# Alternating the weight pieces of two output chunks, and taking layer norm's sums in two parts

## The chip, the cores and the metric

The kernel runs on one core of a Trainium2 chip. The metric is the device time of one execution in microseconds (us); less is better. A core has five engines that run their own instruction streams and wait for each other by semaphores: TensorE (PE), VectorE (DVE), ScalarE (ACT), GpSimd (POOL) and SyncE (SP, which here only starts DMAs).

## The reference

One call computes two blocks of a network on a sequence of T = 256 positions with 2048 channels, all in float32. The first block is a mixer (gated linear attention, FFT mixing, long convolution, short convolution), cross attention and a gated feed-forward layer. The second is a Conformer layer with a causal convolution and then a layer of differential attention. The change lies in the Conformer layer:

```python
def _layer_norm(x, g, b):
    mu = jnp.mean(xf, axis=-1, keepdims=True)
    xc = xf - mu
    y = xc * lax.rsqrt(jnp.mean(xc * xc, axis=-1, keepdims=True) + EPS)
    return y * g + b

def _conformer_layer(x, norm_g, w_in, dw_w, dw_b, ln_g, ln_b, w_out):
    h = _rms_norm(x, norm_g)
    a, b, z = jnp.split(h @ w_in, 3, axis=-1)           # 2048 columns each
    y = a * jax.nn.sigmoid(b)
    y = _depthwise_causal_conv(y, dw_w, dw_b)           # 31 taps
    y = jax.nn.silu(_layer_norm(y, ln_g, ln_b))
    y = y * jax.nn.silu(z)
    return x + y @ w_out
```

The mean and the variance of the layer norm go over all 2048 channels, so no channel can be normalised before the convolution of the last one is done.

## The kernel before, in words

**Matmuls in parts.** A float32 product is made from three passes over rounded parts: each operand is split into a rounded first part (hi) and the remainder (lo), and PE sums hi·hi, hi·lo and lo·hi. For weights, ACT writes the rounding (`WHI`), and DVE or POOL writes the remainder (`WLO = RAW - WHI`). For the activations of the output projection, the tiles are `Chi` and `Clo`.

**Chunks, pieces, halves.** Every weight matrix is cut into chunks of 512 columns (the list `chunks`, filled by `plan`). The ones that matter here are `("cz", 0..3)`, the gate z; `("co", 0..3)`, the output projection; and `("dk", 0)` behind them. A chunk has 2048 rows in four pieces of 512 rows. A piece is one DMA of 1 MB into one of four `RAW` buffers, and is used as two halves of 256 rows. A half is 12 matmuls of 512 columns on PE: 2 row tiles of 128 x 2 halves of the sequence x 3 passes. `WHI` and `WLO` hold four halves. Every chunk sums in a pair of PSUM banks, even and odd chunks in different pairs. The halves of all chunks form one long line, which every engine walks through in the same order.

**Order of the other work.** Whatever is not a weight half is a step in the table `behind`, keyed by (chunk, half). Each engine's program has the same loop: at half h, prepare weights up to half `ahead(h)`, which is h + 3; then do the steps behind that half that concern it; PE does its matmuls instead of the preparation. `put` and `conv_put` write this table by hand; `conv_put` counts slots, eight per chunk, so that slot 88 is half 0 of `("cz", 3)` and slot 95 its half 7. An engine works strictly in its order. A WHI rounding at half h + 3 waits until PE has used half h - 1.

**The convolution.** DVE runs 31 taps per channel tile, two tiles together, for eight pairs q = 0..7, as `scalar_tensor_tensor` into PSUM (the first tap by ACT); then it subtracts a provisional mean (`centre`) into `CV`. ACT squares (`SQ`). POOL adds up the pairs but for the last into `SUM` and `SSQ`, between its weight remainders; it makes all the remainders of this stretch (`POOL_LO`).

**Layer norm and the tail.** `stats` on PE (line 715) multiplies a matrix of ones with SUM, the last CV tiles, SSQ and the last SQ tiles, one column at a time: 16 narrow matmuls, which the trace shows as 32. DVE makes mean and variance out of them (line 1633), POOL the inverse root, and ACT and DVE scale an identity matrix by each (`DIAG`). `stats_spread` (line 728, the step `statsT`) multiplies ones with the diagonals, so that mean and inverse deviation stand in all partitions. Then, pair by pair, the functions `tail` (lines 1126 and 1646) run a chain over two engines: DVE normalises (two operations on `CV`), ACT applies SiLU into a PSUM bank, DVE multiplies with the gate `ZT`, ACT rounds to `Chi`, DVE takes the remainder to `Clo`. PE needs one pair for each half of the first output chunk.

**The gate.** ACT evicts each cz chunk to `TB` with SiLU, PE transposes it (`zT`) and ACT copies it to `ZT`.

Of the kernel before, what the change touches and what calls it, by code (L numbers as in the profile page):

```python
# [14 lines left out]
P = 128  # L15
# [153 lines left out]
def build_program(nc, I, C, out):  # L169
# [121 lines left out]

    def tap(j, kt):
        r = j * 16 + kt
        return GC[:, 2 + r // 128, r % 128:r % 128 + 1]
# [52 lines left out]
    pieces, halves, ends = [], [], []  # L347
    for by, W, c0, w, r0, kt, order in chunks:
        per, ks = (4, 2) if w == 512 else (16, 16)
        for k in order:  # L350
            src = W[r0 + k * P:r0 + (k + per) * P, c0:c0 + w].rearrange("(k p) c -> p k c", p=P)
            for j in range(per // ks):
                halves.append((len(pieces), j * ks * w, ks, w))
            pieces.append((src, per, w))
        ends.append(len(halves))

    POOL_LO = (ends[number["ca", 0]] + 4, ends[number["co", 0]] + 3)
# [17 lines left out]
    def full(name):  # L375
        return of("w_used", ends[number[name]] - 1)
# [129 lines left out]
    for q in range(2, 8):  # L506
        conv_put(pair_end(q) + 1, ("square", q))
        if q < 7:
            conv_put(pair_end(q) + 2, ("add", q))
# [35 lines left out]
    def pe_program(engine):  # L545
# [168 lines left out]

        def stats():
            b, free = pa.take(("stats",), ("variance", 2))
            e.wait_ge(*free)
            e.wait_ge(*of("added", 6))
            e.wait_ge(*of("centred", 7))
            for n, srcs in enumerate(((SUM[:, 0], SUM[:, 1], CV[:, 14], CV[:, 15]), (SSQ[:, 0], SSQ[:, 1], SQ[:, 2], SQ[:, 3]))):  # L720
                if n == 1:
                    e.wait_ge(*of("squared", 7))
                for t in range(2):
                    for k, src in enumerate(srcs):
                        i = e.matmul(b[:, 2 * n + t:2 * n + t + 1], src[:, t * P:(t + 1) * P], ONE[:, 0:1], k == 0, k == 3)
            i.then_inc(*done("pa", ("stats",)))

        def stats_spread():
            b, free = pb.take(("statsT",), ("normalised", 7))
            e.wait_ge(*free)  # L730
            for n, event in enumerate(("diag_mean", "diag_rstd")):
                e.wait_ge(*of(event, 0))
                for t in range(2):
                    i = e.matmul(b[:, n * T + t * P:n * T + (t + 1) * P], ONE[:, :], DIAG[:, 2 * n + t, :], True, True)
            i.then_inc(*done("pb", ("statsT",)))

# [34 lines left out]
        def step(what, *a):  # L771
# [85 lines left out]
            elif what == "provisional":  # L857
# [5 lines left out]
                i.then_inc(*done("pa", ("provisional",)))  # L863
            elif what == "stats":
# [65 lines left out]
        h = 0  # L930
        for c, name in enumerate(number):
# [4 lines left out]
            for s in behind.get((name, -1), ()):  # L936
                step(*s)
            k = 0
            while k < kt:
                ks = halves[h][2]  # L940
                hi, lo = kc(whi(h), w), kc(wlo(h), w)
                if h == 0:
                    first_half(xhi, xlo, hi, lo, ps)
                    for s in behind.get((name, 0), ()):
                        step(*s)
                    k, h = ks, 1
                    continue
# [20 lines left out]
                for s in behind.get((name, k // ks), ()):  # L968
                    step(*s)
                k += ks  # L970
                h += 1
# [18 lines left out]
    def act_program(engine):  # L990
# [135 lines left out]
        def tail(n):  # L1126
            if 0 <= n - 3 < 8:
                k = 2 * (n - 3)
                e.wait_ge(*of("gate_z", k))
                e.activation(Chi[:, k:k + 2, :], kc(pa.banks[(n - 3) % 2][:, :])).then_inc(*done("T_hi", "y", k))  # L1130
            if 0 <= n - 1 < 8:
                q = n - 1
                e.wait_ge(*of("normalised", q))
                e.wait_ge(*(of("zT", 14) if q < 2 else of("T_lo", "y", 2 * (q - 2))))
                for j in range(2):
                    k = 2 * q + j
                    i = e.activation(pa.banks[q % 2][:, j * T:(j + 1) * T], CV[:, k, :], AF.Silu, scale=gain("lng", k), bias=gain("lnb", k))
                i.then_inc(*done("silu_y", q))

        def step(what, *a):  # L1140
# [141 lines left out]
            elif what == "tail":  # L1282
                tail(k)
# [33 lines left out]
        begun, h = 0, 0  # L1317
        for c, name in enumerate(number):
            for s in behind.get((name, -1), ()):
                step(*s)  # L1320
            first = h
            while h < ends[c]:
                while begun <= ahead(h):
                    e.wait_ge(*(of(f"d_w{halves[begun][0] % 4}", halves[begun][0]) if begun else of("d_w_first", 0)))
                    if begun >= 4:
                        e.wait_ge(*of("w_used", begun - 4))
                    e.activation(whi(begun), raw(begun)).then_inc(*done("w_hi", begun))
                    begun += 1
                for s in behind.get((name, h - first), ()):
                    step(*s)  # L1330
                h += 1
            evict_chunk(name)
# [3 lines left out]
    def dve_program(engine):  # L1336
# [295 lines left out]

        def stats():
            b, dm, sq, var = pa.ap(("stats",)), cols("dm", 2), cols("dm_sq", 2), cols("var", 2)
# [11 lines left out]
        def tail(n):  # L1646
            if 0 <= n - 4 < 8:
                s = slice(2 * (n - 4), 2 * (n - 4) + 2)
                e.wait_ge(*of("T_hi", "y", 2 * (n - 4)))
                e.tensor_tensor(Clo[:, s, :], kc(pa.banks[n % 2][:, :]), f(Chi[:, s, :]), AL.subtract).then_inc(*done("T_lo", "y", 2 * (n - 4)))  # L1650
            if 0 <= n - 2 < 8:
                s, w = slice(2 * (n - 2), 2 * (n - 2) + 2), kc(pa.banks[n % 2][:, :])
                e.wait_ge(*of("silu_y", n - 2))
                e.wait_ge(*of("zT", 2 * (n - 2)))
                e.tensor_tensor(w, w, ZT[:, s, :], AL.mult).then_inc(*done("gate_z", 2 * (n - 2)))
            if n < 8:
                s, b = slice(2 * n, 2 * n + 2), pb.ap(("statsT",))
                e.wait_ge(*of("pb", ("statsT",)))
                e.tensor_tensor(CV[:, s, :], CV[:, s, :], b[:, 0:T].unsqueeze(1).to_broadcast([P, 2, T]), AL.subtract) \
                    .then_inc(*done("centred_y", n))  # L1660
                e.wait_ge(*of("centred_y", n))
                e.tensor_tensor(CV[:, s, :], CV[:, s, :], b[:, T:2 * T].unsqueeze(1).to_broadcast([P, 2, T]), AL.mult) \
                    .then_inc(*done("normalised", n))
# [13 lines left out]
        def step(what, *a):  # L1677
# [110 lines left out]
            elif what == "centre" and k > 1:  # L1788
                centre(k)
            elif what == "stats":  # L1790
                stats()
            elif what == "tail":
                tail(k)
# [33 lines left out]
        begun, h = 0, 0  # L1827
        for c, name in enumerate(number):
            for s in behind.get((name, -1), ()):
                step(*s)  # L1830
            first = h
            while h < ends[c]:
                while begun <= ahead(h):
                    if lo_event(begun)[0] == "lo_dve":
                        e.wait_ge(*of("w_hi", begun))
                        e.tensor_tensor(wlo(begun), raw(begun), f(whi(begun)), AL.subtract).then_inc(*done("lo_dve", begun))
                    begun += 1
                for s in behind.get((name, h - first), ()):
                    step(*s)
                h += 1  # L1840
            evict_chunk(name)
# [3 lines left out]
    def pool_program(engine):  # L1845
# [147 lines left out]
        begun, h = 0, 0  # L1993
        for c, name in enumerate(number):
            for s in behind.get((name, -1), ()):
                step(*s)
            first = h
            while h < ends[c]:
                while begun <= ahead(h):
                    if lo_event(begun)[0] == "lo_pool":  # L2000
                        e.wait_ge(*of("w_hi", begun))
# [143 lines left out]
```

## Time and profile before

| | |
|---|---|
| time, median of 3 runs | 2431.07 us (2430.83 to 2431.66) |
| profiled execution, its own time | 2431.02 us |
| its span in the trace | 2429.2 us |
| PE busy | 2393.5 us, 99% of the span |
| DVE, ACT, POOL busy | 57%, 46%, 13% |
| mean granted clock of PE | 0.994 of full |

Times in the rows are microseconds from the start of the span, so 1838.06 is a moment and not a duration. PE's matmuls are pipelined: the profile gives a 512-column matmul 0.39 us, but the next starts 0.227 us later, so distances between starts measure its pace.

### The profile page before, as it was taken

How to read it: one execution, taken by the hardware profiler on the slowest of the kernel's cores; microseconds unless marked ns; L12 is line 12 of the kernel's file. 1: busy time of each engine (PE TensorE's matmuls, PEld its weight loads, DVE VectorE, ACT ScalarE, POOL GpSimd, SP SyncE). 2: the span in 40 equal slices, each digit the busy share in tenths (PEclk: the TensorE clock that was granted, in tenths of full speed). 3: DMA queues.
4: the chain of work that ended last, by engine and by line, in shares of the span. 5: the costliest groups of instructions: out<-in, count | busy, mean ns of one | idle time of the engine just before them, and what ended most of it. 6: DMA issues, size and time to landing. Idle time of an engine off the chain costs nothing.

```text
span 2429.2 us, 26772 instructions
## 1 busy us (share of the span) xinstructions
PE 2393.5 (99%) x10842; PEld 1951.2 (80%) x10842; DVE 1389.2 (57%) x1840; ACT 1111.5 (46%) x1422; POOL 308.7 (13%) x253
## 2 busy tenths in 40 slices
PE   8999989999999999999999999999998999999999
PEld 6677778888888888888888888888886888877787
DVE  5676646544445554454454555579975565456554
ACT  5433635544434544443344444545545444444553
POOL 1110010000000000000000000059993000011100
PEclk9999999999999999999999999999998999999999
DMA  8585427555444555555555555555553555554454
GB/s 302 174 250 157 148 97 250 173 191 191 166 142 161 196 202 190 190 189 191 193 190 187 194 188 184 183 190 174 194 189 127 184 174 190 191 173 139 139 173 139
DMA packets 218187, 440.65 MB, mean 181 GB/s; under 512 B 9710, under 2 KB 9897, under 8 KB 217360
## 3 DMA queue, kind: packets, MB, share of 16 engines
q1 hardware_dynamic: 213328, 421.88, 51.7%
q0 software_dynamic: 4736, 17.06, 2.2%
q8 instruction: 85, 1.39, 0.2%
q14 instruction: 38, 0.31, 0.0%
HBM read 432.64 MB, written 2.10 MB: 179 GB/s over the span
## 4 chain that ended last, share of the span: by engine, by line
PE 85%; DVE 1%; ACT 1%; issue 0%; POOL 0%; DVEq 0%; ACTq 0%; POOLq 0%
PE ps L96 83%; PE ps L99 3%; ACT ps L102 0%; DVE Clo L108 0%; DVE WLO L108 0%; DVE ST L119 0%; POOL ST L108 0%; DVE CV L108 0%; DVE ps L108 0%; ACT WHI L102 0%; ACT TMP L102 0%; DVE ND L116 0%; ACT ND L102 0%; ACT TB L102 0%; ACT ZT L102 0%
## 5 line engine op out<-in xcount | busy, mean ns | idle before, releaser
L108 DVE TENSOR_TENSOR WLO<-RAW,WHI 128x1024 fp32r<-128x1024 f32 x706 | 861.4, 1223 | 775.5 <-ACT WHI L102 771.2
L102 ACT ACTIVATE WHI<-RAW 128x1024 fp32r<-128x1024 f32 x793 | 837.9, 1059 | 896.0 <-PE ps L96 890.2
L96 PE MATMUL ps<-WHI,Ahi 128*128 128x512 f32 x1904 | 756.6, 398 | 5.1 <-DVE WLO L108 3.1
L96 PE MATMUL ps<-WHI,Alo 128*128 128x512 f32 x1904 | 743.6, 391 | 0.0
L96 PE MATMUL ps<-WLO,Ahi 128*128 128x512 f32 x1904 | 743.0, 391 | 0.0
L96 PEld LDWEIGHTS ps<-WHI,Ahi 128*128 128x128 f32 x1904 | 359.2, 189 | 87.9 <-issue 8.0
L96 PEld LDWEIGHTS ps<-WHI,Alo 128*128 128x128 f32 x1904 | 358.8, 188 | 75.9
L96 PEld LDWEIGHTS ps<-WLO,Ahi 128*128 128x128 f32 x1904 | 359.1, 189 | 75.3 <-issue 2.9
L113 POOL TENSOR_SCALAR ST<-ST 128x1 f32<-128x1 f32 (+3 forms) x53 | 20.0, 377 | 1765.6 <-DVE ST L119 1530.7
L108 POOL TENSOR_TENSOR WLO<-RAW,WHI 128x1024 fp32r<-128x1024 f32 x87 | 206.9, 2406 | 68.2 <-ACT WHI L102 67.9
L116 DVE SCALAR_TENSOR_TENSOR ps<-YT,GC,ps 128x256 f32<-128x256 f32 x480 | 188.7, 482 | 8.0 <-ACT ps L102 8.0
L96 PE MATMUL ps<-WHI,Bhi 128*128 128x512 f32 x384 | 151.9, 396 | 0.0
L96 PE MATMUL ps<-WHI,Blo 128*128 128x512 f32 x384 | 149.7, 390 | 0.0
L96 PE MATMUL ps<-WLO,Bhi 128*128 128x512 f32 x384 | 149.5, 389 | 0.0
L96 PE MATMUL ps<-WHI,Fhi 128*128 128x512 f32 x352 | 137.7, 391 | 0.0
L96 PE MATMUL ps<-WHI,Flo 128*128 128x512 f32 x352 | 137.1, 389 | 0.0
L96 PE MATMUL ps<-WLO,Fhi 128*128 128x512 f32 x352 | 137.0, 389 | 0.0
L96 PE MATMUL ps<-WHI,Dhi 128*128 128x512 f32 x256 | 104.4, 408 | 0.0
L96 PE MATMUL ps<-WHI,Dlo 128*128 128x512 f32 x256 | 100.1, 391 | 0.0
L96 PE MATMUL ps<-WLO,Dhi 128*128 128x512 f32 x256 | 99.9, 390 | 0.0
L96 PEld LDWEIGHTS ps<-WHI,Blo 128*128 128x128 f32 x384 | 72.1, 188 | 15.2
L96 PEld LDWEIGHTS ps<-WLO,Bhi 128*128 128x128 f32 x384 | 72.2, 188 | 14.5
(312 smaller groups left out, 2097.6 us busy)
## 6 DMA issues: line engine op xcount, KB each, us to landing
RAW<-in_w_gate_up SPq DMA_DIRECT2D x88, 1024.0 KB, 4.9
RAW<-in_a_w_in SPq DMA_DIRECT2D x48, 1024.0 KB, 5.1
RAW<-in_w_down SPq DMA_DIRECT2D x44, 1024.0 KB, 5.0
RAW<-in_w_in SPq DMA_DIRECT2D x39, 1024.0 KB, 5.5
RAW<-in_w_xkv SPq DMA_DIRECT2D x32, 1024.0 KB, 5.3
RAW<-in_w_kv SPq DMA_DIRECT2D x32, 1024.0 KB, 5.3
RAW<-in_b_w_in SPq DMA_DIRECT2D x32, 1024.0 KB, 5.3
RAW<-in_w_out SPq DMA_DIRECT2D x16, 1024.0 KB, 5.0
```

What stands on the lines that cost most here:

```text
L96: return self.e.matmul(o, l, r, start=start, stop=stop, skip_group_check=True)
L99: return self.e.transpose(o, i, ident)
L102: return self.e.activation(o, i, func, scale=scale, **kw)
L108: return self.e.tensor_tensor(o, a, b, op)
L113: return self.e.tensor_scalar(o, a, s1, s2, op0, op1)
L116: return self.e.scalar_tensor_tensor(out=o, in0=a, scalar=s, in1=b, op0=op0, op1=op1)
```

## The change

Four things are altered. The sums for layer norm are made in two parts: those of the first seven pairs behind half 0 of the last gate chunk, those of the last pair behind half 3. The spread of the statistics (`statsT`) moves from the end of the last gate chunk to behind its half 4. The chain of the tail is taken apart into four functions, and its steps are put at chosen halves: the first two pairs behind halves 5 to 7 of the gate chunk, the others behind the halves of the output projection; the first pairs use a PSUM bank of the other ring. And the pieces of `("co", 0)` and `("co", 1)` alternate in the line of halves: two halves of chunk 0, two of chunk 1 with the same row tiles, and so on.

```diff
+    def y_bank(q):
+        return pb.ap(("y",)) if q in (0, 1, 2, 5) else pa.banks[q % 3]
...
+    TOGETHER = {("co", 0): ("co", 1)}
+    pieces, halves, line, ends = [], [], [], {}
+
+    def plan_pieces(names):
+        for m in range(len(chunks[number[names[0]]][6])):
+            for name in names:
...
+                k = order[m]
+                src = W[r0 + k * P:r0 + (k + per) * P, c0:c0 + w].rearrange("(k p) c -> p k c", p=P)
+                for j in range(per // ks):
+                    ends[name] = len(halves) + 1
+                    line.append((name, m * (per // ks) + j, (m + 1) * per == kt and (j + 1) * ks == per))
+                    halves.append((len(pieces), j * ks * w, ks, w))
+                pieces.append((src, per, w))
...
-    POOL_LO = (ends[number["ca", 0]] + 4, ends[number["co", 0]] + 3)
+    POOL_LO = (ends["ca", 0] + 4, ends["cz", 3] + 11)
...
-    conv_put(94, ("stats",))
-    put(("co", 0), -1, ("statsT",), ("zT", 3), *[("tail", n) for n in range(5)])
-    put_each(("co", 0), 0, [("tail", n) for n in range(5, 12)])
-
-    for i in range(4):
+    conv_put(88, ("stats_part",))
+    conv_put(91, ("square", 7), ("stats",))
+    conv_put(92, ("statsT",))
+    out_slots = conv_slots + [(("co", i), j) for j0 in range(0, 8, 2) for i in range(2) for j in (j0, j0 + 1)]
+
+    def out_put(slot, *steps):
+        put(*out_slots[slot], *steps)
+
+    out_put(93, ("normal", 0), ("silu_y", 0))
+    out_put(94, ("normal", 1), ("gate_z", 0), ("y_hi", 0), ("y_lo", 0))
+    out_put(95, ("silu_y", 1), ("gate_z", 1), ("y_hi", 1), ("y_lo", 1))
+    out_put(97, ("zT", 3))
+    for q in range(2, 8):
+        out_put(92 + 2 * q, ("normal", q), ("silu_y", q))
+        out_put(93 + 2 * q, ("gate_z", q), ("y_hi", q), ("y_lo", q))
+
+    put_each(("co", 1), 6, [("x5T", 0), ("x5T", 2)])
+    for i in range(1, 4):
...
 # PE
+        def sums(b, groups):
+            for n, srcs in enumerate(groups):
+                for t in range(2):
+                    for k, src in enumerate(srcs):
+                        i = e.matmul(b[:, 2 * n + t:2 * n + t + 1], src[:, t * P:(t + 1) * P], ONE[:, 0:1], k == 0, k == 1)
+            return i
+
+        def stats_part():
+            b, free = pa.take(("stats_part",), ("stats_part", 0))
+            e.wait_ge(*free)
+            e.wait_ge(*of("added", 6))
+            sums(b, ((SUM[:, 0], SUM[:, 1]), (SSQ[:, 0], SSQ[:, 1]))).then_inc(*done("pa", ("stats_part",)))
...
+            e.wait_ge(*of("squared", 7))
+            sums(b, ((CV[:, 14], CV[:, 15]), (SQ[:, 2], SQ[:, 3]))).then_inc(*done("pa", ("stats",)))
...
 # ACT
+        def silu_y(q):
+            e.wait_ge(*of("normalised", q))
+            if q in (3, 4):
+                e.wait_ge(*of("zT", 14))
+            elif q:
+                e.wait_ge(*of("T_lo", "y", 2 * (q - 1 if q < 3 else q - 3)))
...
+        def y_hi(q):
+            e.wait_ge(*of("gate_z", 2 * q))
+            e.activation(Chi[:, 2 * q:2 * q + 2, :], kc(y_bank(q)[:, :])).then_inc(*done("T_hi", "y", 2 * q))
...
 # DVE
+        def stats_part():
+            e.wait_ge(*of("pa", ("stats_part",)))
+            e.tensor_scalar(cols("part", 4), pa.ap(("stats_part",))[:, 0:4], 1.0 / D, AL.mult).then_inc(*done("stats_part", 0))
...
-            e.tensor_scalar(dm, b[:, 0:2], 1.0 / D, AL.mult).then_inc(*done("variance", 0))
+            e.stt(dm, b[:, 0:2], 1.0 / D, part[:, 0:2], AL.mult, AL.add).then_inc(*done("variance", 0))
+            e.stt(var, b[:, 2:4], 1.0 / D, part[:, 2:4], AL.mult, AL.add).then_inc(*done("variance", 1))
             e.wait_ge(*of("variance", 0))
-            e.tensor_tensor(sq, dm, dm, AL.mult).then_inc(*done("variance", 1))
+            e.tensor_tensor(sq, dm, dm, AL.mult).then_inc(*done("mean_sq", 0))
+            e.wait_ge(*of("mean_sq", 0))
             e.wait_ge(*of("variance", 1))
-            e.stt(var, b[:, 2:4], 1.0 / D, sq, AL.mult, AL.subtract).then_inc(*done("variance", 2))
+            e.tensor_tensor(var, var, sq, AL.subtract).then_inc(*done("variance", 2))
```

The functions `normal`, `gate_z` and `y_lo` of DVE hold the operations of the old `tail`, one pair each. The loops of all engines now walk through `line` instead of chunk by chunk.

On PE, around the sums, the order before is this. `ONE` is the matrix of ones, `SUM`, `CV`, `SSQ`, `SQ` are the sums and squares of the layer norm, `Ahi`/`Alo` the operand of the gate chunk.

```order
L96 MATMUL ps<-WHI,Alo 128x512
L96 MATMUL ps<-ONE,SUM 128x1 x2
L96 MATMUL ps<-ONE,CV 128x1 x2
L96 MATMUL ps<-ONE,SUM 128x1 x2
L96 MATMUL ps<-ONE,CV 128x1 x2
L96 MATMUL ps<-ONE,SSQ 128x1 x2
L96 MATMUL ps<-ONE,SQ 128x1 x2
L96 MATMUL ps<-ONE,SSQ 128x1 x2
L96 MATMUL ps<-ONE,SQ 128x1 x2
L96 MATMUL ps<-WHI,Ahi 128x512
```

After it, the first part stands by itself between half 0 and half 1:

```order
L96 MATMUL ps<-WHI,Ahi 128x512
L96 MATMUL ps<-WLO,Ahi 128x512
L96 MATMUL ps<-WHI,Alo 128x512
L96 MATMUL ps<-ONE,SUM 128x1 x4
L96 MATMUL ps<-ONE,SSQ 128x1 x4
L96 MATMUL ps<-WHI,Ahi 128x512
```

The other eight (CV and SQ) stand behind half 3. In both kernels the matmuls with the diagonals follow one half (12 wide matmuls) later: before, that was half 7, and the transposes of `TB` and the first matmul with `Chi` came right behind them; now it is half 4, and halves 5 to 7 come between.

On DVE, around the last pair of channel tiles (`ps<-YT,GC,ps` are the taps, `ST` holds the small columns of the statistics):

```order
 L108 TENSOR_TENSOR CV<-ps,MU 128x512
-L116 SCALAR_TENSOR_TENSOR ps<-YT,GC,ps 128x256 x60
+L116 SCALAR_TENSOR_TENSOR ps<-YT,GC,ps 128x256 x46
+L112 TENSOR_SCALAR ST<-ps 128x4
+L116 SCALAR_TENSOR_TENSOR ps<-YT,GC,ps 128x256 x14
 L108 TENSOR_TENSOR CV<-ps,MU 128x512
-L112 TENSOR_SCALAR ST<-ps 128x2
-L108 TENSOR_TENSOR ST<-ST 128x2
-L116 SCALAR_TENSOR_TENSOR ST<-ps,ST 128x2
+L116 SCALAR_TENSOR_TENSOR ST<-ps,ST 128x2 x2
+L108 TENSOR_TENSOR ST<-ST 128x2 x2
 L112 TENSOR_SCALAR DIAG<-IDN,ST 128x128 x2
```

An operation that reads PE's first sums now stands inside the taps of the last pair, and one small operation more stands ahead of the diagonals.

On ACT, from the square of the last pair on, the order now is this (`ps<-CV,GC` is SiLU, `Chi<-ps` the rounding of the operand, `TB` the eviction of the last gate chunk):

```order
L102 ACTIVATE SQ<-CV 128x512
L102 ACTIVATE DIAG<-IDN,ST 128x128 x2
L102 ACTIVATE WHI<-RAW 128x1024 x2
L102 ACTIVATE ps<-CV,GC 128x256 x2
L102 ACTIVATE WHI<-RAW 128x1024
L102 ACTIVATE Chi<-ps 128x512
L102 ACTIVATE WHI<-RAW 128x1024
L102 ACTIVATE ps<-CV,GC 128x256 x2
L102 ACTIVATE Chi<-ps 128x512
L102 ACTIVATE TB<-ps,ST 128x512 x2
L102 ACTIVATE WHI<-RAW 128x1024
L102 ACTIVATE ps<-CV,GC 128x256 x2
```

Before, `TB` and `ZT` came ahead of the first SiLU, and the first two pairs' SiLU stood side by side; now each SiLU and each `Chi` stands between roundings of weights.

## Rows read from the trace of the kernel before

**Rows 1.** The page, part 1: busy time, share of the span, instructions.
```profile
PE 2393.5 (99%) x10842; PEld 1951.2 (80%) x10842; DVE 1389.2 (57%) x1840; ACT 1111.5 (46%) x1422; POOL 308.7 (13%) x253
```
**Rows 2.** Waits, 1815 to 1870: engine, line, releaser; us in total, times, longest.
```profile
PE ps L96 <- DVE Clo L108: 8.8, 5, 6.5
```
**Rows 3.** Stretches: length, busy us of PE, PEld, DVE, ACT, POOL; PE clock; DMA.
```profile
1819.50:1822.10 2.60, 2.60 (x26) 2.60 (x24) 0.00 (x0) 0.00 (x0) 0.93 (x1) 1.00 0.30 31
1822.30:1829.00 6.70, 6.70 (x20) 5.54 (x21) 3.15 (x5) 1.64 (x3) 3.31 (x3) 0.50 0.37 142
1838.10:1842.60 4.50, 4.50 (x11) 3.54 (x12) 2.57 (x4) 2.28 (x5) 0.00 (x0) 0.50 0.00 0
284.70:287.30 2.60, 0.32 (x2) 0.00 (x0) 2.60 (x5) 1.14 (x2) 0.00 (x0) 1.00 0.05 16
```
**Rows 4.** Timeline of PE: start, us, engine, line, operation; idle before and releaser.
```profile
1802.19 0.39 PE L96 MATMUL ps<-WHI,Ahi 128*128 128x512 f32 x1
...
1804.91 1.04 PE L99 MATMUL ps<-IDN,TB 128*128 128x128 f32 x8
1805.71 0.47 PE L96 MATMUL ps<-WHI,Ahi 128*128 128x512 f32 x1
...
1808.56 0.39 PE L96 MATMUL ps<-WHI,Ahi 128*128 128x512 f32 x1
...
1819.44 0.50 PE L96 MATMUL ps<-ONE,SUM 128*128 128x1 f32 x4
...
1822.03 0.86 PE L96 MATMUL ps<-ONE,SSQ 128*128 128x1 f32 x4
...
1823.60 0.77 PE L96 MATMUL ps<-WHI,Ahi 128*128 128x512 f32 x1
...
1828.87 1.13 PE L96 MATMUL ps<-DIAG,ONE 128*128 128x128 f32 x8
...
1868.21 0.60 PE L99 MATMUL ps<-IDN,X 128*128 128x128 f32 x4
```
**Rows 5.** Timeline of DVE, last taps to the first normalising.
```profile
1782.13 23.59 DVE L116 SCALAR_TENSOR_TENSOR ps<-YT,GC,ps 128x256 f32<-128x256 f32 x60
1805.76 0.69 DVE L108 TENSOR_TENSOR CV<-ps,MU 128x512 f32<-128x512 f32 x1
...
1823.78 0.16 DVE L112 TENSOR_SCALAR ST<-ps 128x2 f32<-128x2 f32 x1 [17.32 <-PE ps L96]
...
1825.48 2.67 DVE L112 TENSOR_SCALAR DIAG<-IDN,ST 128x128 f32<-128x128 f32 x2 [1.15 <-POOL ST L108]
...
1830.03 2.73 DVE L108 TENSOR_TENSOR CV<-CV,ps 128x512 f32<-128x512 f32 x4 [1.89 <-PE ps L96]
```
**Rows 6.** Timeline of ACT behind half 1 of the last gate chunk.
```profile
1808.82 1.06 ACT L102 ACTIVATE WHI<-RAW 128x1024 fp32r<-128x1024 f32 x1 [1.22 <-PE ps L96]
...
1812.44 0.61 ACT L102 ACTIVATE SQ<-CV 128x512 f32<-128x512 f32 x1
```
**Rows 7.** Timeline of POOL beside DVE's second scaling.
```profile
1825.69 2.37 POOL L108 TENSOR_TENSOR WLO<-RAW,WHI 128x1024 fp32r<-128x1024 f32 x1 [0.25 <-ACT WHI L102]
```
**Rows 8.** One tile's instructions: ns min/median/max, first and last start, form.
```profile
L112 DVE TENSOR_SCALAR RDIAG<-IDN,ST x2: 279/280/281, 230.0 to 230.2; 128x128 f32<-128x128 f32 x2
...
L112 DVE TENSOR_SCALAR DIAG<-IDN,ST x2: 286/1376/2466, 1825.5 to 1825.7; 128x128 f32<-128x128 f32 x2
```
**Rows 9.** The tail's chain: two SiLUs in the timeline, and three tiles.
```profile
1838.01 1.06 ACT L102 ACTIVATE ps<-CV,GC 128x256 f32<-128x256 f32 x2 [3.16 <-DVE Clo L108]
...
1841.80 1.06 ACT L102 ACTIVATE ps<-CV,GC 128x256 f32<-128x256 f32 x2 [2.22 <-DVE Clo L108]
...
L108 DVE TENSOR_TENSOR ps<-ps,ZT x8: 693/700/700, 1833.4 to 1857.6; 128x512 f32<-128x512 f32 x8
...
L102 ACT ACTIVATE Chi<-ps x8: 572/574/580, 1834.3 to 1859.9; 128x512 fp32r<-128x512 f32 x8
L108 DVE TENSOR_TENSOR Clo<-ps,Chi x8: 683/684/693, 1837.2 to 1860.5; 128x512 fp32r<-128x512 f32 x8
```

More of the change, by code:

```diff
@@ L345, in build_program @@
         plan(("do", i), "dve", "b_w_out_2", i * 512)
[L347 to L355, printed above, removed]
-    POOL_LO = (ends[number["ca", 0]] + 4, ends[number["co", 0]] + 3)
+    TOGETHER = {("co", 0): ("co", 1)}
[3 more added lines that the diff above has]
+            for name in names:
+                _, W, c0, w, r0, kt, order = chunks[number[name]]
+                per, ks = (4, 2) if w == 512 else (16, 16)
+                k = order[m]
[5 more added lines that the diff above has]
+                pieces.append((src, per, w))
+    for name in number:
+        if name in TOGETHER:
+            plan_pieces((name, TOGETHER[name]))
+        elif name not in TOGETHER.values():
+            plan_pieces((name,))
+    POOL_LO = (ends["ca", 0] + 4, ends["cz", 3] + 11)
     def lo_event(h):
@@ L375, in full @@
     def full(name):
-        return of("w_used", ends[number[name]] - 1)
+        return of("w_used", ends[name] - 1)
     def psum(name):
@@ L935, in pe_program @@
             seq = [k + j for k in order for j in range(4 if w == 512 else 16)]
[L936 to L947, printed above, removed]
+            ks = halves[h][2]
+            k = part * ks
+            hi, lo = kc(whi(h), w), kc(wlo(h), w)
+            if part == 0:
+                for s in behind.get((name, -1), ()):
+                    step(*s)
+            if h == 0:
+                first_half(xhi, xlo, hi, lo, ps)
+            else:
                 e.wait_ge(*of(*lo_event(h)))
@@ L1316, in act_program @@
         e.activation(cols("begin", 1), HALF[:, 0:1]).then_inc(*done("act_begun", 0))
-        begun, h = 0, 0
-        for c, name in enumerate(number):
-            for s in behind.get((name, -1), ()):
-                step(*s)
[L1321 to L1332, printed above, removed]
+        begun = 0
+        for h, (name, part, last) in enumerate(line):
+            if part == 0:
+                for s in behind.get((name, -1), ()):
+                    step(*s)
+            while begun <= ahead(h):
+                e.wait_ge(*(of(f"d_w{halves[begun][0] % 4}", halves[begun][0]) if begun else of("d_w_first", 0)))
+                if begun >= 4:
+                    e.wait_ge(*of("w_used", begun - 4))
+                e.activation(whi(begun), raw(begun)).then_inc(*done("w_hi", begun))
+                begun += 1
+            for s in behind.get((name, part), ()):
+                step(*s)
+            if last:
+                evict_chunk(name)
     def dve_program(engine):
@@ L1825, in step @@
                 t_lo("o", 2 * k, pa, ("o", 2 * k))
-        begun, h = 0, 0
-        for c, name in enumerate(number):
-            for s in behind.get((name, -1), ()):
-                step(*s)
[L1831 to L1841, printed above, removed]
+        begun = 0
+        for h, (name, part, last) in enumerate(line):
+            if part == 0:
+                for s in behind.get((name, -1), ()):
+                    step(*s)
+            while begun <= ahead(h):
+                if lo_event(begun)[0] == "lo_dve":
+                    e.wait_ge(*of("w_hi", begun))
+                    e.tensor_tensor(wlo(begun), raw(begun), f(whi(begun)), AL.subtract).then_inc(*done("lo_dve", begun))
+                begun += 1
+            for s in behind.get((name, part), ()):
+                step(*s)
+            if last:
+                evict_chunk(name)
     def pool_program(engine):
@@ L1992, in pool_program @@
         e.dma_start(FH[:, :, :, :], C["fh"]).then_inc(*landed("d_fd", 2))
[L1993 to L2007 removed]
+        begun = 0
+        for h, (name, part, last) in enumerate(line):
+            if part == 0:
+                for s in behind.get((name, -1), ()):
+                    step(*s)
+            while begun <= ahead(h):
+                if lo_event(begun)[0] == "lo_pool":
+                    e.wait_ge(*of("w_hi", begun))
+                    e.tensor_tensor(wlo(begun), raw(begun), f(whi(begun)), AL.subtract).then_inc(*done("lo_pool", begun))
+                begun += 1
+            for s in behind.get((name, part), ()):
+                step(*s)
+            if last:
+                evict_chunk(name)
     def sp_program(engine):
```

103 lines of the change are left out of this document (44 added, 59 removed).

## The prediction, made before the changed kernel was run

> **What bounds the kernel now.** I read the page first: TensorE (PE) is busy for 99% of the span [rows 1], so a change is worth only what it gives back of PE's waits and of its lower clock. Then the waits of PE around the changed place: 8.8 us in five waits for VectorE's (DVE's) second parts of the new operand, the longest 6.5 us [rows 2]. The table of stretches then shows the clock: 1.2 GHz instead of 2.4 from about 1822.3 to 1829.0 and from 1838.1 to 1842.6 [rows 3]. The timeline of PE gives the scale: one half piece of weights (12 matmuls of 512 columns) starts every 2.72 us (1802.19 to 1804.91) at the full clock [rows 4].
>
> How much is lost there in all? Take 1802.19 (half 1 of the last gate chunk begins) to 1868.21 (transposes after the ninth half of the output projection) [rows 4]: 66.02 us. In it lie 7 + 9 = 16 halves, 43.5 us at 2.72; 32 narrow matmuls of one column, of which the first 24 took 2.59 us (1819.44 to 1822.03), so 3.45 us; three groups of 8 matmuls of 128 columns (two of transposes, one that spreads the statistics), 0.80 us each (1804.91 to 1805.71), 2.4 us; and 0.13 us more for the half behind each such group (1805.71 to 1808.56 is 2.85), 0.4 us. Sum 49.8 us. Lost: 16.2 us. Cross-check: the waits are 8.8 us; the slow clock costs 0.7 us on the last 8 narrow ones (1.57 us for 0.86), 2.55 us on the half from 1823.60 to 1828.87 (5.27 for 2.72) and about 2.2 us after 1838.06; that is 14.3, and what is left is the emptying and refilling of PE at each wait.
>
> **The change, part by part.** I number the halves of the last gate chunk 0 to 7 and call those behind it A, B, ... in program order. The number of PE instructions is unchanged; the sum is made by moving the 49.8 us of work and asking where PE still waits.
>
> *Sums of layer norm in two parts.* Before: 32 narrow matmuls in one piece. Now 16 behind half 0 and 16 behind half 3: 1.72 us each. Half 1 starts 1802.19 + 1.78 = 1803.97. DVE now has, 46 taps into its last pair of channel tiles, an instruction that waits for the first 16. The pair's 60 taps run 23.59 us from 1782.13 [rows 5], 0.393 each, so DVE arrives at 1800.2 and can go on only at about 1804.15 plus 0.2: it stalls 4.1 us. Behind it are queued 14 taps and the last centring, which ended at 1806.45 [rows 5] and now ends at 1810.6. ScalarE (ACT) squares it behind a weight rounding that waits for half 2. Half 2 now ends at 1810.34 (1803.97 + 2.72 + 0.80 + 2.85); by the spacing of [rows 6] (0.26 behind PE's half, 1.06 for the rounding, square 0.6) the square is there at 1812.2. PE asks for it at the end of half 3, 1813.06. So the new DVE stall is hidden, with 0.85 us to spare; each us beyond that would be paid in full. Bounds: 0, and 4.1 us if none of it were covered; I take 0.
>
> *From the sums to the two diagonals.* PE's second part ends at about 1814.8, half 4 runs to 1817.5, and then comes the matmul that needs the diagonals (before: half 7, which ran at half clock and so lasted 5.27 us and covered everything). What must happen in between: DVE's small operations (one more than before, 0.2 us by the 0.16 us of the first of them), the inverse root on GpSimd (POOL), two 128x128 scalings on DVE. Before, this took from 1823.78 to 1828.15, 4.37 us [rows 5], because the second scaling lasted 2.47 us [rows 8]: it started at 1825.68 and POOL's 2.37 us subtraction at 1825.69 [rows 7], and it ended 0.08 us after that. The same operation on the same shape takes 0.28 us elsewhere [rows 8]. Now POOL's subtraction is released by the same ACT sequence (two scalings of the identity, then one rounding), so it again starts some 1.95 us after DVE's first small operation (now at 1815.0), at 1816.9, while DVE's scalings start at 1816.85 and 1817.05: the second meets it again and is done at about 1819.4. PE waits from 1817.5 to 1819.4: 1.9 us, and 0.1 for the refill. Bounds: 0 if DVE's pair slips through (1817.35 is before 1817.5); 2.2 if both are caught. I take 2.0, since the nearest row is the same pair in the same company.
>
> The Trainium skill has the reason, and it speaks against this change: "Advanced Engine Details and Errata", VectorE Performance Modes, says that VectorE's second SBUF port is shared with GpSimd and that two-port instructions and GpSimd's block each other. By that rule the scaling waits for the POOL subtraction wherever they overlap; the trace agrees (2466 ns against 280). Without the rule the sum would be 2.0 us better.
>
> *First operand tiles behind the gate chunk.* Once the spread statistics are there (1820.55, by the 1.16 us between PE's first diagonal matmul and DVE's first use [rows 4, 5]), halves 5, 6, 7 run on PE, 1820.2 to 1828.5, where before PE stood idle. DVE normalises two pairs in 2.7 us, done 1821.9 and 1823.3. First pair: SiLU on ACT 1.06 (to 1823.0), gating 0.70 behind the second pair's normalising (1824.0), rounding 0.57 behind a weight rounding that waits for half 5 (1824.95), remainder 0.68 (1825.7) [rows 9]. Half A needs it at 1828.5: 2.8 us early. Second pair: its SiLU sits in ACT's queue behind the weight rounding released by half 6 (ends 1825.8): 0.25 + 1.05 + 1.06 + 0.70 + 0.57 + 0.68 and small gaps, 1830.2; half B needs it at 1831.2: 1.0 early. The 6.5 us wait goes.
>
> *Alternating pieces.* Before, each half of the first output chunk needed a new pair every 2.72 us while the chain made one in 3.8 (SiLU to SiLU, 1838.01 to 1841.80 [rows 9]), which gave the four later waits of [rows 2]. Now two halves of chunk 0 are followed by two of chunk 1 with the same operands, so PE takes a pair per 5.44 us. ACT has per pair two roundings, a SiLU and an operand rounding, 3.75 us; DVE 2.8 us, and 5.2 where it also makes remainders of weights. Both fit. Third pair: evicting the last gate chunk (some 1.3, an estimate from the two SiLUs of 1.06 over as many elements), rounding, SiLU, transposes' copy lie ahead; by the same steps 1836.9 against 1840.2. The later waits go. DMA: same sizes and same order of consumption in time, four buffers; no cost. The first evictions of the projection are later and closer together (two halves apart), needed at the earliest two halves later: 2.6 us of work in 5.4, nothing.
>
> *Clock.* No stretch of PE is left like the two ahead of the drops: 2.6 us and more of one-column matmuls in a row, and a wait of 6.5. The narrow ones come 1.7 us at a time between full halves, and the wait of 2 us is no longer than the idle 2.3 of the 2.6 us from 284.7 on, which the clock survived at 1.00 [rows 3]. So I take full clock throughout. "TensorE: Matmul & The Clock Gate", Part 1, in the Trainium skill says that the gate follows how busy PE has recently been; the rows agree (0.50 behind the narrow matmuls and behind the wait), and by it a 2 us wait next to diagonal matmuls is the place where it could still fall.
>
> **Sum.** 49.8 + 2.0 = 51.8 instead of 66.02: 14.2 us less. The profiled execution took 2431.02 us (span 2429.2 and 1.8 around it), 0.05 from the median of 2431.07. Forecast 2431.0 - 14.2 = 2416.8 us. Everything behind it is bound by PE and moves up whole.
>
> **Rivals.** (a) DVE's scalings slip through, or POOL's start falls later: no wait at the diagonals, 2414.8. For: 0.1 to 0.2 us decide. Against: the same sequence before. (b) The clock falls once all the same, behind the wait at the diagonals: at the 6.8 us that a drop lasted here, half of it is lost, 3.4 us: 2420.2. For: a wait and a diagonal group close together. Against: 2.3 us survived. (c) The square of the last pair or the second operand pair comes late, since their margins are 0.85 and 1.0 us and in-order queues couple three engines: a further 1 to 3 us and with it a clock drop, 2418 to 2423. (d) Slower than before: the alternation is paced by the engines' queues. If each pair's SiLU can only start once ACT has been released by the last half and PE then waits for its remainder, a pair costs 4.7 (chain from PE's release) + 2.7 = 7.4 us instead of 5.44, 2.0 more for each of 8 pairs, 16 us: 2432.8. It decides from the point where ACT has no lead of a slot; by my chain it has one from the third pair on, so this is unlikely. (e) The change does not do what it says, and the waits only move to other places of the same length: 2431.
>
> **Numbers.** Forecast 50%, (a) 15%, (b) 12%, (c) 16%, (d) 3%, (e) 4%. The range from 2414.0 to 2422.0 holds forecast, (a), (b) and most of (c). 0.2%, 4.9 us, is what a measurement can tell from no change; faster by more than that: 0.94; within: 0.03; slower: 0.03.
>
> **What would show it.** Right: clock 1.00 over the whole stretch; PE's waits there only one, of about 2 us, for DVE's DIAG scaling; DVE's small 128x4 operation behind a stall of 4 us; the second DIAG scaling above 2 us long, ending with POOL's subtraction; the first output half right behind half 7. Wrong: PE waiting for Clo, for the squares, or for a weight remainder; a row of clock 0.50; the DIAG scalings 0.28 us each (then (a)).

## The result, and the profile after

The changed kernel takes 2423.84 us (median of 6 runs, 2421.79 to 2424.32) against 2431.24 us before (6 runs, 2430.72 to 2432.34). The ratio is 0.9969, with a 95% interval from 0.9958 to 0.9979: 7.4 us faster, where 14.2 were forecast. The time lies 1.8 us above the range. The profiled execution took 2423.74 us with a span of 2421.9. Half of the expected gain is missing, so the question is where it went.

The page's line of busy times answers to [rows 1]; next to nothing moved in it, since the change moves work and removes none.

```profile
PE 2390.3 (99%) x10842; PEld 1949.7 (81%) x10842; DVE 1389.3 (57%) x1842; ACT 1110.7 (46%) x1422; POOL 308.2 (13%) x253
```

The waits of PE from 1795 to 1870 (engine, line, releaser; us in total, times, longest) answer to [rows 2]:

```profile
PE ps L96 <- DVE Clo L108: 3.6, 1, 3.6
PE ps L96 <- DVE DIAG L112: 1.2, 1, 1.2
```

8.8 us in five waits became 4.8 us in two. The second was forecast, the first was not. The timeline of PE shows where each stands (start, us, operation; in brackets the wait before):

```profile
1802.51 0.94 PE L96 MATMUL ps<-ONE,SUM 128*128 128x1 f32 x8
...
1813.44 0.95 PE L96 MATMUL ps<-ONE,CV 128*128 128x1 f32 x8
...
1818.01 0.60 PE L96 MATMUL ps<-DIAG,ONE 128*128 128x128 f32 x4
1819.81 0.71 PE L96 MATMUL ps<-DIAG,ONE 128*128 128x128 f32 x4 [1.20 <-DVE DIAG L112]
...
1828.57 0.39 PE L96 MATMUL ps<-WHI,Chi 128*128 128x512 f32 x1
...
1864.14 0.39 PE L96 MATMUL ps<-WHI,Chi 128*128 128x512 f32 x1
1868.61 0.77 PE L96 MATMUL ps<-WHI,Chi 128*128 128x512 f32 x1 [3.63 <-DVE Clo L108]
...
1873.87 0.46 PE L96 MATMUL ps<-WHI,Chi 128*128 128x512 f32 x1
```

Up to 1864.14 PE runs through the place where it lost 16 us before, with one wait of 1.2 us. Then it stands for 3.63 us, ahead of the last half of output chunk 0, for the last channel pair's `Clo`. And the table of stretches (length, busy us of PE, PEld, DVE, ACT, POOL, the clock, DMA) shows what this wait brings with it:

```profile
1802.00:1864.80 62.80, 61.60 (x299) 51.45 (x298) 33.12 (x55) 35.34 (x52) 39.19 (x19) 1.00 0.52 173
1864.90:1868.50 3.60, 0.08 (x1) 0.00 (x0) 2.53 (x3) 1.70 (x3) 0.00 (x0) 0.82 0.39 150
1868.70:1873.80 5.10, 5.10 (x12) 4.01 (x13) 2.36 (x2) 0.93 (x1) 0.00 (x0) 0.50 0.47 135
```

The clock falls to 1.2 GHz during the wait, and the half from 1868.61 to 1873.87 takes 5.26 us instead of 2.72. Together: 3.79 us of standing (the half starts at 1868.61 instead of 1864.14 + 0.68 = 1864.82, since 1864.14 is the tenth of twelve matmuls, 0.227 us apart) and 2.54 us of slow clock, 6.3 us.

Why is the last `Clo` so late? The chain of waits for this stretch, followed back from PE, is a ping-pong between DVE and ACT (start, us, what):

```profile
1852.52 1.23 DVE WLO L108
1853.74 0.61 DVE CV L108
...
1855.60 0.55 ACT ps L102
1856.16 0.99 ACT WHI L102
...
1858.31 0.70 DVE ps L108
...
1859.54 1.06 ACT WHI L102
...
1860.62 1.23 DVE WLO L108
1861.85 0.61 DVE CV L108
...
1863.71 0.55 ACT ps L102
1864.26 0.99 ACT WHI L102
...
1866.42 0.70 DVE ps L108
...
1867.14 0.61 ACT Chi L102
...
1867.77 0.70 DVE Clo L108
```

From slot 107 of the line on (slot 96 is the first half of the output projection), DVE makes the remainders of the weights (`WLO`) itself, and in its queue they stand between the steps of the last two channel pairs. Its timeline there:

```profile
1852.52 1.23 DVE L108 TENSOR_TENSOR WLO<-RAW,WHI 128x1024 fp32r<-128x1024 f32 x1 [1.49 <-ACT WHI L102]
1853.66 1.40 DVE L108 TENSOR_TENSOR CV<-CV,ps 128x512 f32<-128x512 f32 x2
1857.17 1.23 DVE L108 TENSOR_TENSOR WLO<-RAW,WHI 128x1024 fp32r<-128x1024 f32 x1 [2.11 <-ACT WHI L102]
1858.31 0.69 DVE L108 TENSOR_TENSOR ps<-ps,ZT 128x512 f32<-128x512 f32 x1
1859.67 0.69 DVE L108 TENSOR_TENSOR Clo<-ps,Chi 128x512 fp32r<-128x512 f32 x1 [0.67 <-ACT Chi L102]
1860.62 1.23 DVE L108 TENSOR_TENSOR WLO<-RAW,WHI 128x1024 fp32r<-128x1024 f32 x1 [0.25 <-ACT WHI L102]
```

Pair 6's normalising (`CV<-CV,ps`, 1853.66) waits behind a remainder that waits for ACT's rounding. ACT's SiLU then waits for the normalising. ACT's next rounding stands behind that SiLU, DVE's next remainder waits for that rounding, and the gating stands behind the remainder. One pair takes from 1852.52 to 1860.62, 8.1 us, where PE takes 5.44 for it. Neither engine is full: DVE is idle for 2.11 us in the middle.

PE, for its part, does not take the pairs evenly. It uses the two pairs of a piece one half after the other, 2.72 us apart, and then none for the two halves of chunk 1; 5.44 us is only the mean. Pair 6 is wanted at 1862.10 (1864.82 - 2.72), and its `Clo` was ready at 1860.36, 1.7 us early. Pair 7 is wanted 2.72 us later and was ready 8.1 us later, at 1868.46, which is 3.6 us late.

### The profile page after: what moved, and what is told of

The parts are those of the page before. It is cut to its first block, busy times and chain, and to the rows that moved or that the text cites. A ratio compares the mean times of both kernels' runs of the same rounds, so it can differ in the third digit from the quotient of the medians.

```text
span 2421.9 us, 26777 instructions
## 1 busy us (share of the span) xinstructions
PE 2390.3 (99%) x10842; PEld 1949.7 (81%) x10842; DVE 1389.3 (57%) x1842; ACT 1110.7 (46%) x1422; POOL 308.2 (13%) x253
## 4 chain that ended last, share of the span: by engine, by line
PE 86%; DVE 1%; ACT 1%; issue 0%; POOL 0%; DVEq 0%; POOLq 0%; ACTq 0%
PE ps L96 83%; PE ps L99 3%; DVE WLO L108 0%; ACT WHI L102 0%; POOL ST L108 0%; DVE ST L119 0%; ACT TMP L102 0%; DVE ND L116 0%; DVE DIAG L112 0%; DVE CV L108 0%; DVE X L108 0%; DVE ps L108 0%; ACT ND L102 0%; ACT Ahi L102 0%; ACT ps L102 0%
```

## The experiments

The first question was whether this ping-pong is the cause, or whether the last pairs are late for another reason. Two kernels break it in different ways. The first takes the remainders away from DVE:

```diff
-    POOL_LO = (ends["ca", 0] + 4, ends["cz", 3] + 11)
+    POOL_LO = (ends["ca", 0] + 4, ends["cz", 3] + 16)
```

> The changed kernel with one number altered: POOL makes the weight remainders of all 16 halves of the two alternating chunks, so that none of them stands in DVE's queue between the steps of the last two channel pairs. Theory A (a ping-pong of queues: DVE's remainder waits for ACT's rounding, which stands behind a SiLU that waits for DVE's normalising, which stands behind the remainder before): PE's wait of 3.6 us for Clo at 1868.6 goes, and with it the 6.8 us of half clock behind it; the one wait left there is the one for DIAG (1.2 us); 2423.8 - 7 = 2417 us. Theory B (the chain of two engines for the last pairs is too long by itself, whoever makes the remainders): the wait stays above 2 us, 2422 to 2424. Theory C (POOL at 2.4 us a half falls behind PE at 2.72): PE waits for POOL's remainders, 2420 or more.

Measured: 2417.49 us (5 runs, 2415.82 to 2418.23), ratio to before 0.9945 (0.9931 to 0.9958). All of theory A came. PE's waits from 1790 to 1890:

```profile
PE ps L96 <- DVE DIAG L112: 1.2, 1, 1.2
PE ps L99 <- DVE X L108: 0.3, 1, 0.3
```

and the clock over the whole stretch:

```profile
1800.00:1870.00 70.00, 68.80 (x334) 57.62 (x333) 34.09 (x58) 41.73 (x62) 51.75 (x24) 1.00 0.53 180
```

POOL, at 2.4 us a half, kept up with PE, so theory C fell. The second kernel leaves every operation on its engine and changes only the order on DVE:

```diff
-        out_put(92 + 2 * q, ("normal", q), ("silu_y", q))
+        out_put({6: 102, 7: 103}.get(q, 92 + 2 * q), ("normal", q))
+        out_put(92 + 2 * q, ("silu_y", q))
```

> The changed kernel with the same work on every engine, only the order on DVE altered: the normalising of pairs 6 and 7 stands two and three slots earlier (102 and 103 instead of 104 and 106), ahead of the first weight remainder that DVE makes. Theory A (ping-pong of queues): the SiLUs of pairs 6 and 7 no longer wait for DVE, the last Clo is ready about 0.7 us before PE asks for it, no wait and no half clock, 2417 us. Theory B (it is the amount of work: DVE has 4.9 us more of remainders in that stretch, or the port that it shares with POOL): order alone helps little, the wait stays above 2 us, 2421 to 2424.

Measured: 2417.4 us (5 runs, 2415.97 to 2417.95), ratio 0.9942 (0.993 to 0.9955): the same as with the work taken away. So it was not the amount of DVE's work. Its timeline shows the two last normalisings ahead of the first remainder, and the SiLU no longer between them and the roundings:

```profile
1846.29 2.72 DVE L108 TENSOR_TENSOR CV<-CV,ps 128x512 f32<-128x512 f32 x4
...
1851.17 1.40 DVE L108 TENSOR_TENSOR CV<-CV,ps 128x512 f32<-128x512 f32 x2
1852.75 1.23 DVE L108 TENSOR_TENSOR WLO<-RAW,WHI 128x1024 fp32r<-128x1024 f32 x1 [0.18 <-ACT WHI L102]
...
1858.02 0.69 DVE L108 TENSOR_TENSOR Clo<-ps,Chi 128x512 fp32r<-128x512 f32 x1 [0.67 <-ACT Chi L102]
...
1863.46 0.69 DVE L108 TENSOR_TENSOR Clo<-ps,Chi 128x512 fp32r<-128x512 f32 x1 [0.67 <-ACT Chi L102]
```

The two `Clo` are 5.44 us apart, PE's own pace, instead of 8.1. A third kernel undoes the ping-pong for one pair only, as a half dose:

```diff
-        out_put({6: 102, 7: 103}.get(q, 92 + 2 * q), ("normal", q))
+        out_put({7: 103}.get(q, 92 + 2 * q), ("normal", q))
```

> The changed kernel with the normalising of pair 7 alone ahead of DVE's weight remainders; that of pair 6 stays between them. Theory A (ping-pong of queues), by the changed kernel's own times: pair 6 is ready as there, pair 7 at about 1865.9 instead of 1868.5, against 1864.8 where PE asks for it: a wait of 1.1 us, and the clock holds: 2418.5 us. If the loss were all or nothing, or by the work on DVE: 2423.8 or 2417.4.

Measured: 2419.18 us (5 runs, 2418.53 to 2420.16), ratio 0.9951 (0.9939 to 0.9964). PE's waits from 1790 to 1890 in its trace:

```profile
PE ps L96 <- DVE DIAG L112: 1.2, 1, 1.2
PE ps L96 <- DVE Clo L108: 0.9, 1, 0.9
PE ps L99 <- DVE X L108: 0.3, 1, 0.3
```

0.9 us where 1.1 was expected, and no fall of the clock with it. So it is not all or nothing. Leaving pair 7's normalising behind the remainder as well takes the wait from 0.9 to 3.6 us and adds the slow clock: 4.7 us between the medians (2423.84, of another set of runs, and 2419.18).

The second question was the wait for DIAG. Two kernels, both with POOL making all remainders as in the first. In one, ACT makes the two scalings in place of DVE:

```diff
-            e.tensor_scalar(DIAG[:, 2, :], IDN[:, :], rs[:, 0:1], AL.mult)
-            e.tensor_scalar(DIAG[:, 3, :], IDN[:, :], rs[:, 1:2], AL.mult).then_inc(*done("diag_rstd", 0))
...
+                e.activation(DIAG[:, 2, :], IDN[:, :], scale=rs[:, 0:1])
+                e.activation(DIAG[:, 3, :], IDN[:, :], scale=rs[:, 1:2]).then_inc(*done("diag_rstd", 0))
```

> The kernel of e1_pool_lo with the two scalings by the inverse deviation on ACT, behind the rounding of the gate chunk's half 7, instead of on DVE. If DVE's second scaling is late because GpSimd's subtraction runs beside it (2.47 us beside 0.28 elsewhere), ACT, which took 0.39 us for the same shape in the kernel before, is done about 1.4 us sooner, and PE's wait of 1.2 us for DIAG goes: 2417.5 - 1.3 = 2416.2 us. If the wait comes from the chain ahead of the scalings (sums, inverse root), it stays and the time with it, 2417.5.

Measured: 2416.69 us (5 runs, 2415.76 to 2417.07), ratio 0.9939 (0.9925 to 0.9952). The wait is gone from the trace: of PE's waits from 1790 to 1890 only the 0.3 us for X is left. The gain of 0.8 us in the medians is within their spread; the table at the end of this section shows it more sharply. In the other, the scalings stay on DVE, and only their company is taken away:

```diff
-        return ("lo_pool" if POOL_LO[0] <= h < POOL_LO[1] else "lo_dve"), h
+        return ("lo_pool" if POOL_LO[0] <= h < POOL_LO[1] and h != ends["cz", 3] - 1 else "lo_dve"), h
```

> The kernel of e1_pool_lo, where the remainder of the gate chunk's half 7 alone is made by DVE instead of GpSimd, so that no GpSimd subtraction runs beside DVE's two scalings. Theory (GpSimd's work beside it holds the second scaling up): both scalings take 0.28 us, PE's wait for DIAG goes, 2416.2 us. Rival (the length belongs to the operation at this place, such as reading what GpSimd has just written): the second scaling stays above 2 us and the wait at 1.2, 2417.5.

Measured: 2415.65 us (5 runs, 2414.57 to 2416.74), ratio 0.9935 (0.9923 to 0.9948). The tile's line in the changed kernel and then in this one (ns min/median/max, first and last start):

```profile
L112 DVE TENSOR_SCALAR DIAG<-IDN,ST x2: 286/1372/2458, 1817.1 to 1817.3; 128x128 f32<-128x128 f32 x2
```

```profile
L112 DVE TENSOR_SCALAR DIAG<-IDN,ST x2: 282/285/288, 1817.2 to 1817.4; 128x128 f32<-128x128 f32 x2
```

Same operation, same place, 2458 ns beside POOL's subtraction and 288 without it. PE's eight matmuls with the diagonals then run as one group of 1.05 us with no wait before or in it. This kernel is the fastest of the study: 15.5 us under before and, across sets of runs, 8.2 us under the changed kernel.

The third question was what the parts of the change give alone. The alternation alone, on the kernel before:

```diff
+    TOGETHER = {("co", 0): ("co", 1)}
...
-    put_each(("co", 0), 0, [("tail", n) for n in range(5, 12)])
+    for n, slot in zip(range(5, 12), ((0, 0), (0, 1), (1, 0), (1, 1), (0, 2), (0, 3), (1, 2))):
+        put(("co", slot[0]), slot[1], ("tail", n))
```

> The kernel before with the alternation of the pieces of the first two output chunks alone; sums in one part, spread and tail behind the end of the gate chunk as before, the tail's later steps behind the next halves of the line. If the parts act as the prediction's steps say: the wait of 6.5 us and both stretches of half clock stay, the four later waits (2.3 us, with the refill about 3) go: 2428 us. Rival: the alternation alone is most of the gain, since PE then has two halves for each pair while the tail catches up: 2424 or less.

Measured: 2430.0 us (11 runs, 2429.16 to 2431.48), ratio 0.9996 (0.9987 to 1.0005): nothing that can be told from no change, and 2 us short of the expected 2428. Waits of PE from 1790 to 1890:

```profile
PE ps L96 <- DVE Clo L108: 6.5, 1, 6.5
PE ps L96 <- POOL WLO L108: 1.1, 2, 0.7
PE ps L99 <- ACT TB L102: 0.3, 1, 0.3
PE ps L99 <- DVE X L108: 0.3, 1, 0.3
```

The four short waits for `Clo` went, as expected, and 1.1 us of waits for POOL's remainders came. The tail keeps ACT from rounding weights until 1842, POOL starts late, and DVE's own remainders then run beside POOL's:

```profile
1864.45 1.60 DVE L108 TENSOR_TENSOR WLO<-RAW,WHI 128x1024 fp32r<-128x1024 f32 x1 [4.04 <-ACT WHI L102]
1867.23 2.17 DVE L108 TENSOR_TENSOR WLO<-RAW,WHI 128x1024 fp32r<-128x1024 f32 x1 [1.17 <-ACT WHI L102]
```

```profile
1864.92 3.40 POOL L108 TENSOR_TENSOR WLO<-RAW,WHI 128x1024 fp32r<-128x1024 f32 x1
```

On DVE 1.6 and 2.2 us for an operation of 1.23, and on POOL 3.40 us for one that takes 2.40 elsewhere. The sums in two parts alone (the first behind half 0 of the last gate chunk, the second still behind half 6):

```diff
+    conv_put(88, ("stats_part",))
     conv_put(94, ("stats",))
```

> The kernel before with the sums in two parts alone (first part behind half 0 of the last gate chunk, second behind half 6, everything else as before). The half clock from 1822 on should go, since only 1.7 us of narrow matmuls stand in a row. Theory A (the slow clock there is covered by the chain from the sums to the first Clo, 14.2 us, which starts only 0.6 us earlier): the wait of 6.5 us grows to 8 or 9 and the time is 2430.6. Rival (the slow clock is on the path, as the prediction's sum counts it): 2431.2 - 3.3 = 2428 us.

Measured: 2429.32 us (11 runs, 2427.21 to 2430.14), ratio 0.9992 (0.9983 to 1.0001), between the two theories and told apart from neither. The trace says more: the half clock of 1822 is gone, so it came from the long row of narrow matmuls, and the one from the long wait is still there; PE's waits:

```profile
PE ps L96 <- DVE Clo L108: 8.9, 5, 6.5
PE ps L96 <- DVE DIAG L112: 1.2, 1, 1.2
```

The wait of 6.5 us did not grow, so the slow half 7 had been on the path after all (the gate's eviction and transposes stand behind it); part of its worth went to the new wait of 1.2 us for DIAG, which it had covered. Last, everything but the alternation:

```diff
-    TOGETHER = {("co", 0): ("co", 1)}
+    TOGETHER = {}
...
-        out_put(92 + 2 * q, ("normal", q), ("silu_y", q))
-        out_put(93 + 2 * q, ("gate_z", q), ("y_hi", q), ("y_lo", q))
+        out_put(94 + q, ("normal", q), ("silu_y", q))
+        out_put(95 + q, ("gate_z", q), ("y_hi", q), ("y_lo", q))
```

> The changed kernel without the alternation: sums in two parts and first pairs behind the gate chunk as there, but the output chunks one after the other, pair q made behind halves q - 2 and q - 1 of the first. DVE's own remainders start only behind the tail, so the ping-pong of queues is absent too. If the alternation is what lets PE take a pair in 5.44 us instead of 2.72 while the two engines make one in 3.8 or more, PE waits 1 to 2 us at each of the six later pairs: 7 to 11 us over e1_pool_lo, 2425 to 2428. Rival (the early first pairs are all that matters, as the alternation alone gave 1 us): 2418 to 2420.

Measured: 2429.13 us (11 runs, 2427.35 to 2430.96), ratio 0.9992 (0.9984 to 1.0001). The rival (2418 to 2420) fell clearly, and the time lies 1.1 us above the range of the other theory (2425 to 2428). In PE's timeline:

```profile
1836.66 0.47 PE L96 MATMUL ps<-WHI,Chi 128*128 128x512 f32 x1 [2.04 <-DVE Clo L108]
1841.26 0.47 PE L96 MATMUL ps<-WHI,Chi 128*128 128x512 f32 x1 [1.62 <-DVE Clo L108]
1845.86 0.47 PE L96 MATMUL ps<-WHI,Chi 128*128 128x512 f32 x1 [1.60 <-DVE Clo L108]
```

Every pair costs 4.60 us (1841.26 to 1845.86) where a half is 2.72. It is even slower than the 3.8 us of before. The SiLUs show why, first in the kernel before, then in this one:

```profile
1845.60 1.06 ACT L102 ACTIVATE ps<-CV,GC 128x256 f32<-128x256 f32 x2 [1.27 <-DVE Clo L108]
```

```profile
1837.87 1.06 ACT L102 ACTIVATE ps<-CV,GC 128x256 f32<-128x256 f32 x2 [2.08 <-DVE CV L108]
```

Before, a SiLU was released by the last pair's `Clo`, because a later pair's normalising had been done already, beside ACT's rounding. Now each pair's normalising (1.40 us on DVE) stands behind that `Clo` and ahead of the SiLU, so it is a link of the chain. A weight rounding stands between SiLU and `Chi` in both kernels, so it is not the difference. In the changed kernel the third to fifth pairs take the same 4.60 us (`ps<-CV,GC` at 1838.30 and 1842.90), but there PE takes a pair only every 5.44 us.

By the medians neither half of the change gives a gain that can be told from none; together they give 7.4 us, and 13.6 once the ping-pong is out. The traces allow a finer comparison. Counted from the end of half 0 of the last gate chunk (1802.19 before, 1802.51 in the changed kernel) to the end of the span, the work is the same up to the place that differs and the program's start drops out. One trace each:

| kernel | us from that point to the end | less than before | gain by medians |
|---|---|---|---|
| before | 627.0 | | |
| changed | 619.4 | 7.6 | 7.4 |
| POOL makes the remainders | 613.0 | 14.0 | 13.6 |
| two normalisings earlier | 613.1 | 13.9 | 13.7 |
| one normalising earlier | 614.1 | 12.9 | 12.0 |
| scalings on ACT | 611.5 | 15.5 | 14.5 |
| no POOL beside the scalings | 611.5 | 15.5 | 15.5 |
| alternation alone | 625.9 | 1.1 | 1.1 |
| sums in two parts alone | 624.7 | 2.3 | 1.8 |
| all but the alternation | 624.2 | 2.8 | 2.0 |

Both ways of removing the wait for DIAG save the same 1.5 us over the kernel with POOL's remainders, and the two parts alone, 1.1 and 2.8 us, do not add up to what they give together.

## Why the prediction was wrong, point by point

**The scale of the loss** (16.2 us between two fixed points, [rows 4]) held within 1 us: with the ping-pong out, the gain is 13.6 to 13.7 us by the medians and 14.0 by the traces. The sum gives 14.2, and 14.8 with the 1.4 us that the wait at the diagonals really cost. Of the difference, 0.3 us is a new wait for X, and each of the two halves behind the narrow matmuls took 0.15 us longer, which the sum left out; the rest is open.

**Sums in two parts.** DVE's stall before the 128x4 operation was 3.83 us against a forecast of 4.1. PE's second group of narrow matmuls stands at 1813.44 right behind half 3, with no wait for the squares. Hidden, as forecast.

**The diagonals.** The second scaling took 2.46 us beside POOL's subtraction. PE's second four matmuls start at 1819.81, and in a row they would have at about 1818.45, so 1.4 us were lost, not 2.0: the four with the mean's diagonals do not wait, which the step overlooked. The cause was shown by taking POOL's subtraction away: 288 ns.

**First tiles behind the gate chunk.** `ps<-WHI,Chi` starts at 1828.57, against 1828.5 forecast. The closeness is luck in part: this trace runs 0.3 us late at half 0 and loses 0.3 us behind the narrow matmuls, and the diagonals cost 0.6 us less. No wait for the first two pairs, as forecast.

**Alternating pieces: the step that failed.** It compared work with time: "DVE 2.8 us, and 5.2 where it also makes remainders of weights. Both fit." The amount does fit in 5.44 us, and the experiment that changed only the order shows that it fits. But for the last two pairs the order that was told chained the two engines to each other twice per pair, 8.1 us, and this was not followed through: the working stopped at the third pair. The step also took the demand for even, a pair in 5.44 us, where PE asks for pair 7 only 2.72 us after pair 6; so the round of pair 6 left a lead of 1.7 us, and the round of pair 7 used it up and came out 3.6 us short. The rival (d) named a coupling by the engines' queues, with its price at 7.4 us a pair, but held it to be over after the second pair and did not look at the place where DVE takes over the remainders.

**Clock.** "Full clock throughout" failed with it, by consequence: a wait of 3.6 us took the clock to 0.50 for a half and cost 2.5 us. Where no such wait stood, the clock held at 1.00, beside the 1.7 us of narrow matmuls and beside a wait of 1.2 us, as forecast; in the kernel without the alternation it held through six waits of up to 2.0 us. "TensorE: Matmul & The Clock Gate" in the Trainium skill, Part 1, has the clock follow how busy PE has recently been. For the waits the traces agree: PE was busy for 0.08 of 3.60 us, and 0.50 came behind it. For the narrow matmuls, where the prediction says the same, the busy time does not show it: PE counts as busy for all of 1819.50 to 1822.10, and the clock fell behind that stretch [rows 3]. That the row of narrow matmuls brought the fall is shown by the kernel with the sums in two parts alone, where the clock stayed at 1.00 there.

**DMA, evictions.** No wait of PE for either, but one of 0.3 us for X, which is new.

**What the range left out.** It ended at 2422.0 with rival (c), a late pair and a clock drop, counted up to 2423. What happened is of the kind of (c), but at the last pair and not at the second: a wait that cost 3.8 us, more than its 1 to 3, and a clock drop of 2.5, less than the 3.4 of (b). Together 6.3 us, which gives 2423.1 from the forecast; the 0.7 us left over is within the spread of the runs.

## What to carry to other kernels

When steps are placed into in-order queues, follow the alternation of engines step by step for every stretch in which the makers change, not just for the first steps: two engines that each have time to spare can still be slower together than the consumer. Compare what they make with each single demand and not with its mean. A wait is cured as well by moving one operation ahead of another in a queue as by taking work away. And once a stage has no cover left, look at what a long wait costs beyond itself, here 2.5 us of slow clock on top of 3.8.

## What the runs showed of the hardware

DVE and POOL got in each other's way in two places. The one-input scaling of 128x128 on DVE, 0.28 us alone, stood until POOL's subtraction ended (2.46 us). "Advanced Engine Details and Errata" in the Trainium skill, VectorE Performance Modes, says that VectorE's second SBUF port is shared with GpSimd and that two-port instructions and GpSimd's block each other, and the rows agree, 2458 ns against 288.

The two-input subtraction of 128x1024 on DVE, 1.23 us alone, took 1.60 and 2.17 us beside POOL's in the kernel with the alternation alone. At first sight the two share something there, but the moments fit taking turns. DVE's first began at 1864.45, 0.47 us before POOL's next one at 1864.92, and took 0.37 us too long. It ended at 1866.05, and POOL's took 1.0 us too long (3.40 for 2.40). DVE's second began at 1867.23, 1.09 us before POOL's ended at 1868.32, and took 0.94 us too long. Each operation lost nearly what it overlapped of one that had begun before it. These are three cases in one trace, and no run was made to test it.

The start of the program differs from execution to execution. The first narrow matmul stands at 1802.51 in the changed kernel's trace, at 1800.98 and 1802.73 in the first two experiments, where nothing ahead of it differs. The spans differ by 1.8 us between these two, and so do these moments (1.75 us), while from that point to the end the two take the same 613.0 and 613.1 us and their medians are 0.1 us apart. Over all traces with this code ahead the moment goes from 1800.98 to 1803.57, about as far as a kernel's runs spread (1.3 to 3.6 us); that the spread of the runs without a trace has the same origin is not shown. A single profile is therefore not to be compared by its whole span to better than 2 us, but from a common point behind the start it can be.
